# Closing the modulation tiles: transposes with a VectorE sum, and fp32r products of high and low parts

### Which function is being tuned?

```python
mod_x = jnp.split(jax.nn.silu(c) @ w_ada[l] + b_ada[l], 6, axis=-1)
sh1, sc1, gt1, sh2, sc2, gt2 = mod_x      # gt1: tiles 4, 5; sh2, sc2: 6 to 9; gt2: 10, 11
hx = modulate(rms_norm(x, norm1), sh1, sc1)
...
x = x + gt1[..., None, :] * branch_merge(attn_x, gla_x, ga, gg, w_br_attn, w_br_gla, w_out)
x = x + gt2[..., None, :] * sq_relu_mlp(modulate(rms_norm(x, norm2), sh2, sc2), w_mlp1, w_mlp2)
```

### What does the change do?

Tiles 6 to 9 are closed by four transposes of `ada_sum` into a bank, and VectorE sums each transposed 128x128 block along its free axis before it adds the bias. For tiles 4, 5 and 10 ScalarE rounds `ada_sum` to its high part and VectorE subtracts to get the low part, both into buffers that are otherwise idle then; TensorE multiplies each by a broadcast column of ones in fp32r and adds the two in the bank. Tile 11 is closed as before. ScalarE's rounding stands at the tile's last summing step in its plan, VectorE's subtraction behind the second piece of the next weight tile. The load of `p` waits until tile 10 is closed.

```diff
 GT_TILES = (4, 5, 10, 11)
+GT_PARTS = (4, 5, 10)
@@ woven
             if i in cuts:
                 self.steps.append(("cut", after, cuts.index(i)))
+            if i == 1:
+                self.steps += [("gtcut", int(m[3:])) for m in self.sums if int(m[3:]) in GT_PARTS]
@@ TensorE
-                    if tile in GT_TILES:
-                        last = ada_fin(o, tile)
+                    if tile in GT_PARTS:
+                        every = ones_r[:, 0:1].broadcast_to([P, P])
+                        pe.wait_ge(gt_lo, GT_PARTS.index(tile) + 1)
+                        pe.matmul(o[:, :], every, small_hi[:, 0:NC], start=True, stop=False)
+                        last = pe.matmul(o[:, :], every, small_lo[:, 0:NC], start=False, stop=True)
                     else:
                         pe.wait_ge(ada_sum_done, ADA_ORDER.index(tile) + 1)
                         for b in range(4):
-                            last = pe.matmul(o[:, b:b + 1], ada_sum[:, b * P:(b + 1) * P], ones[:, 0:1],
-                                             start=True, stop=True)
+                            last = pe.transpose(o[:, b * P:(b + 1) * P], ada_sum[:, b * P:(b + 1) * P], ident)
@@ ScalarE
+                    hi_part(ones_r[:, :], ones[:, 0:1]).then_inc(pick_ready, 1)
...
                     act.wait_ge(small_lo_done, 2)
+                    act.wait_ge(group_done, GROUP_AT["ada10", 0] + 1)
                     hi_part(small_hi[:, 0:512], p_in).then_inc(small_hi_done, 1)
+                elif kind == "ada" and step[1] in GT_PARTS and step[2] == 3:
+                    i = GT_PARTS.index(step[1])
+                    act.wait_ge(ada_sum_done, ADA_ORDER.index(step[1]) + 1)
+                    if i > 0:
+                        act.wait_ge(group_done, GROUP_AT[f"ada{GT_PARTS[i - 1]}", 0] + 1)
+                    hi_part(small_hi[:, 0:NC], ada_sum).then_inc(gt_hi, 1)
@@ VectorE
                 if kind == "fin":
-                    c = 4 * int(n[3:])
-                    dve.tensor_tensor(mods[:, c:c + 4, 0], bank[:, 0:4], cols[:, C_ADA + c:C_ADA + c + 4],
+                    c, s = 4 * int(n[3:]), stat[:, 7, 0:4]
+                    chain(dve.tensor_reduce(s, bank[:, :].rearrange("p (b k) -> p b k", b=4), AX, ALU.add))
+                    dve.tensor_tensor(mods[:, c:c + 4, 0], s, cols[:, C_ADA + c:C_ADA + c + 4],
                                       ALU.add).then_inc(evac_dve, 1)
...
+                elif kind == "gtcut":
+                    i = GT_PARTS.index(step[1])
+                    dve.wait_ge(gt_hi, i + 1)
+                    lo_part(small_lo[:, 0:NC], ada_sum, small_hi[:, 0:NC]).then_inc(gt_lo, 1)
```

More of the change, by code:

```diff
@@ L403, in build @@
         strips = sb("strips", [P, 2])
+        ones_r = sb("ones_r", [P, 1], F32R)
         psum = [ctx.enter_context(nc.psum_tensor(f"bank{i}", [P, NC], F32)) for i in range(8)]
@@ L546, in build @@
         ada_sum_done = sem("ada_sum_done")
+        gt_hi, gt_lo = sem("gt_hi"), sem("gt_lo")
         gain_ready = sem("gain_ready")
@@ L1073, in m_gates @@
                     pe.wait_ge(mg_rows, 1)
-                    pe.wait_ge(pick_ready, 2)
+                    pe.wait_ge(pick_ready, 3)
                     for t in range(TT):
```

### What did one profiled run look like?

How to read it: one execution, slowest core, us unless ns; L and a number is a source line. 1 busy time by engine, 2 the same in 40 slices (tenths; PEclk the granted TensorE clock), 3 DMA queues, 4 the chain that set the end, 5 groups by cost and what they waited for, 6 DMA issues and landing times.

```text
span 922.4 us, 14154 instructions
## 1 busy us (share of the span) xinstructions
PE 896.7 (97%) x5144; PEld 766.2 (83%) x5144; DVE 624.5 (68%) x990; ACT 478.7 (52%) x759; POOL 10.0 (1%) x21
## 2 busy tenths in 40 slices
PE   7999999999999999999999999999999999999995
PEld 2788888887788887889999998897888999999984
DVE  2668779879688878765555557766767855555577
ACT  3647545565565575465444444444645744444453
POOL 0200000000000000000000000000000000000000
PEclk9999999999999999999999999999999999999998
DMA  9955212326346877646555558254334665555521
GB/s 360 340 180 178 70 52 86 114 92 200 114 143 227 255 245 246 218 141 210 183 183 182 182 185 270 94 183 141 131 114 159 224 223 198 196 191 193 188 91 46
DMA packets 45376, 162.10 MB, mean 176 GB/s; under 512 B 5616, under 2 KB 5760, under 8 KB 45329
## 3 DMA queue, kind: packets, MB, share of 16 engines
q1 hardware_dynamic: 42896, 155.73, 50.0%
q0 software_dynamic: 1296, 4.02, 1.6%
q10 hardware_dynamic: 1136, 1.70, 0.5%
HBM read 160.39 MB, written 1.05 MB: 175 GB/s over the span
## 4 chain that ended last, share of the span: by engine, by line
PE 82%; DVE 9%; ACT 4%; DMA 3%; issue 2%; SPq 0%; DVEq 0%; ACTq 0%
PE bank L685 68%; DVE w_lo L1657 3%; DMA arena<-in_early 2%; PE bank L857 2%; PE bank L940 1%; PE bank L1137 1%; ACT w_hi L1233 1%; PE bank L847 1%; DMA raw<-in_stream 1%; PE bank L960 1%; PE bank L955 1%; PE bank L1166 1%; PE bank L864 1%; PE bank L805 1%; DVE act_lo L1657 1%
## 5 line engine op out<-in xcount | busy, mean ns | idle before, releaser
L1657 DVE TENSOR_TENSOR w_lo<-raw,w_hi 128x1024 fp32r<-128x1024 f32 x244 | 288.1, 1220 | 161.8 <-ACT w_hi L1233 161.5
L1233 ACT ACTIVATE w_hi<-raw 128x1024 fp32r<-128x1024 f32 x244 | 245.0, 1051 | 195.1 <-PE bank L685 165.4
L685 PE MATMUL bank<-w_hi,act_lo 128*128 128x512 f32 x720 | 293.0, 407 | 0.1
L685 PE MATMUL bank<-w_lo,act_hi 128*128 128x512 f32 x720 | 281.3, 391 | 0.0
L685 PE MATMUL bank<-w_hi,act_hi 128*128 128x512 f32 x720 | 280.8, 390 | 0.0
L685 PE MATMUL bank<-act_lo,w_hi 128*128 128x256 f32 x640 | 183.0, 286 | 3.6 <-DVE act_lo L1657 2.5
L685 PE MATMUL bank<-act_hi,w_hi 128*128 128x256 f32 x640 | 181.1, 283 | 0.0
L685 PE MATMUL bank<-act_hi,w_lo 128*128 128x256 f32 x640 | 181.0, 283 | 0.0
L685 PEld LDWEIGHTS bank<-w_lo,act_hi 128*128 128x128 f32 x720 | 135.1, 188 | 29.3
L685 PEld LDWEIGHTS bank<-w_hi,act_lo 128*128 128x128 f32 x720 | 135.5, 188 | 26.7 <-issue 1.7
L685 PEld LDWEIGHTS bank<-w_hi,act_hi 128*128 128x128 f32 x720 | 135.6, 188 | 26.2 <-issue 1.4
(11 more groups left out here) (250 smaller groups left out, 782.9 us busy)
## 6 DMA issues: line engine op xcount, KB each, us to landing
raw<-in_stream SPq DMA_DIRECT2D x278, 512.0 KB, 4.5
arena<-in_early SPq DMA_DIRECT2D x14, 512.0 KB, 12.0
res<-in_x ACTq DMA_DIRECT2D x1, 1024.0 KB, 8.9
raw<-in_early SPq DMA_DIRECT2D x2, 512.0 KB, 13.6
arena<-in_ctx SPq DMA_DIRECT2D x1, 1024.0 KB, 13.5
res<-in_x POOLq DMA_DIRECT2D x1, 1024.0 KB, 7.7
arena<-in_norm_final POOLq DMA_DIRECT2D x1, 512.0 KB, 4.4
arena<-in_ple_b POOLq DMA_DIRECT2D x1, 512.0 KB, 5.4
```

Source lines behind the costliest of these rows:

```text
L685: last = pe.matmul(o, left, right, start=start and m == 0, stop=stop and m == 2, skip_group_check=shared)
L1233: return act.activation(o, i, ACT.Copy)
L1657: return dve.tensor_tensor(o, x, hi.bitcast(F32), ALU.subtract)
```

### What were the times without the change?

| | |
|---|---|
| median of 3 runs | 924.65 us (924.34 to 925.21) |
| profiled execution, its own time | 924.22 us |
| its span | 922.4 us |
| TensorE busy | 896.7 us (97%) |
| VectorE busy | 624.5 us (68%) |
| ScalarE busy | 478.7 us (52%) |
| granted TensorE clock, mean | 0.996 |

### What was expected?

TensorE was taken to bound 285 to 345 us; four transposed closings (1.4 us) and three fp32r closings (1.2 us) save 2.6 us, a little less for tile 6, giving 922.2 us, between 921.3 and 924.2.

### Faster or slower?

Run time went up by 0.69%.

The changed kernel takes 931.11 us (930.47 to 932.65, 4 runs) against 924.93 us of the kernel before on the same chip: ratio 1.0069, 95% interval 1.0055 to 1.0083. It is slower by 6.2 us. The span of the profiled execution went from 922.4 to 929.4 us.

What follows compares the result with a forecast made beforehand.

Steps and rivals of the forecast that it cites:

- TensorE bounds the stretch and pays closings in full: 285 to 345 us: TensorE always busy; four transposed closings save 0.35 us each, three fp32r closings 0.40 us each.
- fits in 7 us: Tile 4: sum ready at 306.0 us, closed at 313.27, so 1.3 us of rounding and subtracting fits, even queued.
- on engines with room: VectorE gets four sums and three low parts, about 0.7 us each; ScalarE three roundings at 631 ns; both have room.
- The way to a loss: Seven closings: ScalarE's in-order wait and VectorE's fuller queue hold TensorE 1.3 us each; 6.5 us lost, 931 us; slower 0.07.

### Why was the prediction wrong?

It said 922.2 us (921.3 to 924.2), and the kernel took 931.11, slower by 6.2 us where it forecast 2.4 us less.

**The main cause.** At tile 10 ScalarE, which does its steps in order, stands 6.84 us until VectorE has finished the sum, because its new rounding of that sum is placed ahead of an evacuation, a sigmoid, a table load and the weight roundings. Everything behind it comes 4.1 to 5.4 us late, VectorE's weight cuts and then the low part among it, and TensorE waits 6.18 us. (A weight cut is the subtraction that makes the low part of a weight unit.) This was shown by adding that wait and a rounding that nobody reads to a kernel with only the transposes changed: it went from 923.10 to 928.07 us (ratios to the kernel before 0.9985 and 1.0043). The other way round, in a kernel with the low parts early, tile 10 closed one group later and all added work kept, moving that one rounding behind the evacuation, the sigmoid and the table load cut ScalarE's wait from 6.51 to 2.33 us and brought 928.89 to 925.66 us (ratios 1.0048 and 1.0013).

**That TensorE bounds the stretch and pays closings in full: right, and the price was a little low.** TensorE stood 2.28 us ahead after five closings, where 1.8 us had been summed. From the start of a closing to the second weight product behind it, TensorE's timeline has 1.12 us with the four products (293.88 to 295.00 us) and 0.66 with the transposes (292.43 to 293.09): 0.46 us saved per tile, where 0.35 had been read off the chain. The rows, of the kernel before and then of the changed one:

```profile
293.88 0.95 PE L742 MATMUL bank<-consts,small 128*128 128x1 f32 x8
...
295.00 0.39 PE L685 MATMUL bank<-w_hi,act_hi 128*128 128x512 f32 x1
```

```profile
292.43 0.60 PE L750 MATMUL bank<-consts,small 128*128 128x128 f32 x4
...
293.09 0.39 PE L690 MATMUL bank<-w_hi,act_hi 128*128 128x512 f32 x1
```

The Trainium skill, Perfetto Trace Analysis, section Transposes, advises to make a logical transpose a transpose and not a standard product. The trace bears on that only in part, as the old products also did the summing that VectorE does now: 0.66 against 1.12 us. An fp32 product of 512 columns takes 0.86 us, two fp32r products 0.46. The Trainium skill, FP8 and Floating Point Precision, section TensorE Precision Notes, has fp32 as four passes; 0.86 us is 3.8 times the 0.229 us of one fp32r product here. The transposes by themselves are worth having: 923.10 against 924.58 us.

**That 1.3 us of rounding and subtracting "fits in 7 us": the step that failed.** The 7 us lie between tile 4's finished sum and its closing; the prediction took them for the room at tiles 5 and 10 too, and put the wait there at nothing. In the kernel before, tile 4's sum was ready at 306.0 us for a closing at 313.3, and there TensorE did not wait after the change either. Tile 5's was ready at 323.8 for 329.3; after the change it came at 325.7, TensorE arrived at 327.2, and the low part, behind a weight cut, came 2.10 us too late. Tile 10's sum was ready at 352.3 us and used at 352.6. There was no room at all, and no wait to be seen either: a wait of zero in the old profile meant just in time, not early. Nor was tile 4 without effect. In the changed kernel the weight rounding behind its sum began at 307.24 us in place of 305.08, behind the new rounding and a transfer that landed late, and tile 5's sum came 1.9 us later for it, by an estimate from these times most of the 2.10 us that TensorE waited there. With the low parts early that sum still came at 324.6 us, against 322.8 us with the transposes alone, but TensorE did not wait for tile 5.

**That the added work lies "on engines with room": right on work, wrong on what to ask.** The added instructions are short, and a kernel that keeps all of them in other places took 925.66 us, against 924.28 us of the kernel before on that chip. Busy shares of 85% and 60% say whether work fits, not whether an engine may stand still. ScalarE's rounding costs 0.63 us of work and 6.84 us of waiting.

**The way to a loss was named, with 931 us, and given 7%.** The first half of its mechanism, ScalarE waiting in order for the sum, is what happened. The second, more work of VectorE in front of its weight cuts, was the other way round at tile 10: the low part stood behind a weight cut that came late. And it was priced as 1.3 us at each of seven closings; in fact two of seven waited, 2.10 and 6.18 us, and half clock added 1.2 us. That the total agrees is luck. The old timeline of VectorE around 352 us would have given it far more weight.

**A part of the gain had no way out in any case.** When TensorE comes earlier, the stretch behind tile 10 turns into waits for a merged block (the two gated branches, which VectorE adds up and TensorE then transposes) whose inputs hang on the weight stream (DMA busy 0.92 of 345 to 350 us before, 314 GB/s). In the kernel before the block was ready at 356.28 us and turned at 356.35. With transposes alone 0.7 us was spent waiting there, and with the whole change, the order mended and tile 10 closed a group later 2.6 us.

**What stays open.** 925.66 us is still 1.4 us above the kernel before on the same chip (924.28), and its ratio of 1.0013 stands against 0.9985 for the transposes alone. So in no order that was tried did the fp32r closings pay, and what the rest goes to was not separated: the spans of the two profiled executions differ by 1.0 us only (922.4 and 921.4). Whether a rounding behind the next weight roundings would give 922 us was not tried.

### What carries over to other kernels?

Before putting a step that waits for another engine into an engine's fixed order, look at each place where it will stand: when its input is ready there, and what stands behind it that a third engine needs. Read slack place by place in the old timeline; one comfortable instance says nothing of the others, and a missing wait can mean just in time. When a wait is taken away and another of like size appears further on, both can have the same root, and that root should be tested by adding it alone to a good kernel.

### What did the runs show of the hardware?

After TensorE had idled 6.18 us, the granted clock read 0.50 in the stretch of 355 to 360 us and 0.82 in the next. From the second one on, the fp32r products after the wait started 0.43 us apart and later ones 0.23 us, so they began at 1.2 GHz and went back to 2.4 GHz. The Trainium skill, TensorE: Matmul & The Clock Gate, section Wait — 56ns, not 53.3ns?, has 426.7 and 215.7 ns for 512 columns at the two clocks; the first agrees with 0.43 us, the second is a little under the 0.229 us seen here. After the wait of 2.10 us at tile 5 the products were 0.22 to 0.24 us apart from the second one on.

A product whose 128 weight columns are one column read over and over (a stride of zero) ran at the pace of any other fp32r product: at tile 4 the two closing products started 0.23 us apart, and the next followed 0.24 us later.
